# Three more projection panels as seven quarter products, two of them rotated queries and keys

**Profiler page.** One profiled execution on the slowest core, in us unless ns is written; L12 is line 12 of the kernel. 1 busy time (PEld: TensorE's weight loads), 2 busy tenths in 40 slices (PEclk: granted clock), 3 DMA queues, 4 the chain that ended last, 5 costly groups with the idle time before them and its releaser, 6 DMA issues.

```text
span 1870.2 us, 29605 instructions
## 1 busy us (share of the span) xinstructions
PE 1834.9 (98%) x11608; PEld 1019.9 (55%) x11608; DVE 1336.3 (71%) x1727; ACT 1070.9 (57%) x2044; POOL 340.2 (18%) x212
## 2 busy tenths in 40 slices
PE   7999999999999999999999999999999999999998
PEld 4446664445555565556454466544556555555663
DVE  6777687778737788667467877887776478775763
ACT  5785466456435666555368745654664356675541
POOL 0322022211112332000003230221110223320000
PEclk9999999999999999999999999999999999999999
DMA  5224234367435555433423242245663445444441
GB/s 196 91 90 142 91 125 143 111 158 169 136 107 140 152 131 148 128 138 129 131 69 135 72 161 101 103 143 139 167 157 123 141 122 158 124 132 114 158 146 46
DMA packets 171253, 241.59 MB, mean 129 GB/s; under 512 B 136464, under 2 KB 137706, under 8 KB 150634
## 3 DMA queue, kind: packets, MB, share of 16 engines
q1 hardware_dynamic: 171114, 239.69, 43.0%
HBM read 187.15 MB, written 4.26 MB: 102 GB/s over the span
## 4 chain that ended last, share of the span: by engine, by line
PE 72%; DVE 9%; ACT 7%; issue 5%; POOL 3%; SPq 2%; DMA 2%; DVEq 0%; ACTq 0%; POOLq 0%
PE PS L718 71%; DVE X L1642 2%; DVE wsp L1639 1%; ACT wsp L1194 1%; POOL X L2153 1%; DVE M L1639 1%; DMA X<-X 1%; POOL T L2153 1%; POOL Y L2153 1%; DVE Y L1642 1%; SPq L685 1%; ACT X L1283 1%; SPq L617 1%; PE PS L1006 1%; DVE Y L1902 1%
## 5 line engine op out<-in xcount | busy, mean ns | idle before, releaser
L718 PE MATMUL PS<-hT,wsp 128*128 128x512 f16 (+3 forms) x4680 | 994.1, 370 | 6.8 <-DVE wsp L1639 4.8
L718 PEld LDWEIGHTS PS<-hT,wsp 128*128 128x128 f16 x4680 | 450.5, 98 | 509.0 <-issue 13.7
L1639 DVE SCALAR_TENSOR_TENSOR wsp<-stage,wsp 128x2048 f16<-128x2048 f32 (+2 forms) x184 | 349.3, 1902 | 64.8 <-ACT wsp L1194 46.1
L718 PE MATMUL PS<-ys,wsp 128*128 128x512 f16 x1536 | 341.4, 379 | 0.0
L1194 ACT ACTIVATE wsp<-stage 128x2048 f16<-128x2048 f32 x124 | 235.5, 1899 | 17.3 <-PE PS L718 16.8
L718 PEld LDWEIGHTS PS<-ys,wsp 128*128 128x128 f16 x1536 | 149.2, 98 | 173.6 <-issue 3.4
L718 PE MATMUL PS<-wsp,hT 128*128 128x256 f16 x1728 | 193.2, 273 | 0.0
L718 PEld LDWEIGHTS PS<-wsp,hT 128*128 128x128 f16 x1728 | 168.5, 98 | 22.8 <-issue 2.3
L2153 POOL TENSOR_TENSOR X<-X,K 128x1024 f32<-128x1024 f32 x26 | 64.6, 2483 | 460.9 <-DMA X<-X 460.9
L1642 DVE TENSOR_TENSOR X<-X 128x256 f32<-128x256 f32 (+3 forms) x78 | 75.9, 990 | 61.1 <-POOL X L2153 54.2
L1283 ACT ACTIVATE X<-PS 128x512 f32<-128x512 f32 (+1 forms) x88 | 50.9, 592 | 107.8 <-PE PS L718 85.8
(11 more groups left out here) (217 smaller groups left out, 2287.3 us busy)
## 6 DMA issues: line engine op xcount, KB each, us to landing
stage<-panels SPq DMA_DIRECT2D x152, 1024.0 KB, 5.0
X<-X SPq DMA_DIRECT2D x120, 128.0 KB, 2.4
X<-panels SPq DMA_DIRECT2D x8, 1024.0 KB, 4.8
xres<-x SPq DMA_DIRECT2D x8, 512.0 KB, 5.3
Y<-sums SPq DMA_DIRECT2D x8, 512.0 KB, 5.6
M<-sums SPq DMA_DIRECT2D x8, 512.0 KB, 5.6
Y<-T SPq DMA_DIRECT2D x32, 128.0 KB, 2.6
Y<-Y SPq DMA_DIRECT2D x24, 128.0 KB, 3.6
```

The costliest lines, as they stand in the source:

```text
L718: return pe.matmul(o, a, b, start=start, stop=stop, skip_group_check=True)
L1639: return dve.scalar_tensor_tensor(out=o, in0=a, scalar=c, in1=b, op0=op0, op1=op1)
```

**Timings so far.**

- median of 3 runs: 1871.9 us (1870.61 to 1875.15)
- profiled execution: 1872.03 us, span 1870.2 us
- TensorE busy: 1834.9 us, 98%
- VectorE busy: 1336.3 us, 71%
- ScalarE busy: 1070.9 us, 57%
- GpSimd busy: 340.2 us, 18%
- granted TensorE clock, mean: 0.997
- sine product on GpSimd, 128 x 1024, 26 of them: 2.48 us each
- cosine product on VectorE, 128 x 1024, 26 of them: 1.22 us each
- TensorE's waits before the state-space slots, in each layer: 0.7, 0.6 and 1.6 us

**Task.**

```python
def reference(x, pre_norm_g, w_in, b_merge, ..., w_branch, w_out, post_norm_g):   # x: (1, 512, 1024), DEPTH = 2
    cos, sin = _rope_tables(s, HEAD_DIM)
    for l in range(DEPTH):
        h = _rms_norm(x, pre_norm_g[l])
        proj = jnp.einsum('bsd,de->bse', h, w_in[l])
        (xa, ga, z, xbc, dt_raw, qc, kc, vc, gc,
         qd, kd, vd, gd, merge) = _split_columns(proj, IN_SIZES)
        ya = _rglru_branch(xa, ga, ...)
        yb = _ssd_branch(z, xbc, dt_raw, ...)
        yc = _swa_branch(qc, kc, vc, gc, swa_sinks[l], cos, sin)
        yd = _diff_branch(qd, kd, vd, gd, ..., cos, sin)
        ys = jnp.stack([ya, yb, yc, yd], axis=2)
        yproj = jnp.einsum('bsnw,nwd->bsnd', ys, w_branch[l])
        gates = jax.nn.sigmoid((merge + b_merge[l]).astype(jnp.float32)).astype(x.dtype)
        merged = jnp.sum(gates.reshape(bsz, s, N_BRANCH, d) * yproj, axis=2)
        out = jnp.einsum('bsd,de->bse', merged, w_out[l])
        x = x + _rms_norm(out, post_norm_g[l])
    return x

def _apply_rope(x, cos, sin):        # for the queries and keys of yc and yd
    ...
    return jnp.concatenate([x1 * c - x2 * s, x2 * c + x1 * s], axis=-1).astype(x.dtype)

def _diff_branch(...):
    q = _apply_rope(q.reshape(bsz, s, DIFF_HEADS, 2, HEAD_DIM), cos, sin)
    k = _apply_rope(k.reshape(bsz, s, DIFF_HEADS, 2, HEAD_DIM), cos, sin)
    ...
        attn = p[:, :, 0] - lam * p[:, :, 1]
        return jnp.einsum('bhqk,bkhe->bqhe', attn.astype(v.dtype), v)
```

**Change tried.** Panels 44 (first differential queries), 46 (first differential keys) and 66 (merge gates 11) join FAST. For the two rotated ones the combinations C11, C12, C22 and C21 are written scaled into rraw, three by VectorE and one by ScalarE, and the cosine product follows C21 in the next slot; the DMA that swaps rows waits for C21 and C12. Slot 66 is also the end of the last pair of heads, so its turning, its norm and its gating move into the list of a seven-product slot. For all 13 rotated panels the sine product moves from GpSimd to VectorE, where it stands ahead of the addition. The sums of activations of the first two pairs are made one slot earlier (14 and 15 for 15 and 16), and ScalarE's first decays of the state-space mixer stand in the middle of slot 17 and no longer at its end.

```diff
--- before.py
+++ after.py
@@ -86,7 +86,7 @@
 OUT_SPLIT_IN = {SLOT[("br", 12)] + 2 * c: c for c in range(4)}
 
 
-FAST = [SLOT[("mg", i)] for i in (6, 7, 12, 13, 14, 15)]
+FAST = [SLOT[n] for n in (("mg", 6), ("mg", 7), ("qd", 0), ("kd", 0), ("mg", 11), ("mg", 12), ("mg", 13), ("mg", 14), ("mg", 15))]
 FAST_LATE = SLOT[("mg", 12)]
 QUADS = ("B11", "T3", "T2", "B21", "T1", "B22", "T4")
 
@@ -95,7 +95,7 @@
 ROTATED = ("kc", "qc", "qd", "kd")
 SSD_SLOT = [18, 19, 20, 21, 23, 24, 25, 26]
 SSD_END = {22: 0, 27: 1}
-PAIR_AT = {SLOT[("z", 1)]: 0, SLOT[("z", 1)] + 1: 1, SLOT[("qc", 0)]: 2, SLOT[("qc", 1)]: 3}
+PAIR_AT = {SLOT[("z", 0)]: 0, SLOT[("z", 1)]: 1, SLOT[("qc", 0)]: 2, SLOT[("qc", 1)]: 3}
 TURN_OF = {SLOT[("conv", _i)] + (2 if _i == 8 else 1): _i for _i in (8, 0, 2, 4, 6)}
 SWA0 = SLOT[("qc", 0)] + 3
 DIFF0 = SLOT[("qd", 0)] + 5
@@ -125,7 +125,7 @@
     "df_or": 32, "df_s": 32, "df_sq": 4, "df_y": 8, "dt_raw": 1, "dt_taken": 1, "cs_rows": 1, "rows_out": 16, "seg_in0": 64, "seg_in1": 64, "dta_ready": 1, "dve_free": 102,
     "fin_ss": 4, "fin_sum": 4, "first_cols": 2, "first_hi": 2, "first_in": 16, "first_lo": 2, "first_par": 3,
     "first_turned": 1, "gate_ready": 32, "h_hi": 16, "h_lo": 16, "hi_done": 75 + 7 * len(FAST), "lam_e": 2, "lo_done": 75 + 7 * len(FAST),
-    "products": 5 * len(FAST), "held": 3 * len(FAST), "combined": 3 * len(FAST), "fast_gate": 3 * len(FAST), "sums_made": 3 * len(FAST),
+    "products": 5 * len(FAST), "held": 3 * len(FAST), "combined": 3 * len(FAST), "fast_gate": 3 * len(FAST) - 4, "sums_made": 3 * len(FAST),
     "out_in": 64, "out_hi": 4, "out_lo": 4, "pair_chain": 12, "pair_sum": 8, "pair_hi": 4, "pair_lo": 4, "x_kept": 64,
     "load0": 592, "lru_a2": 8, "lru_beta": 4, "lru_bw": 8, "lru_gates": 8, "lru_par": 1, "lru_v": 8, "lru_vv": 8,
     "lru_w": 8, "lru_ww": 8, "lru_y": 8, "m_acc": 24, "m_hi": 8, "m_lo": 8, "out_sq": 8, "pool_chain": 8,
@@ -191,7 +191,8 @@
 
 def gate_of(p, name):
 
-    return 3 * FAST.index(p) + ("C22", "C12", "C11 and C21").index(name) + 1
+    before_it = sum(1 if PANELS[q][0] in ROTATED else 3 for q in FAST if q < p)
+    return before_it + (1 if PANELS[p][0] in ROTATED else ("C22", "C12", "C11 and C21").index(name) + 1)
 
 
 def early_quads(p):
@@ -678,7 +679,11 @@
                         if SSD_END[p - 2] == 0:
                             load_norm(1)
                     if PANELS[p - 2][0] in ROTATED:
-                        sp.wait_ge(s["act_free"], at("act_free", act_frees(2 * (p - 2) + 1), layer))
+                        if p - 2 in FAST:
+                            sp.wait_ge(s["combined"], at("combined", combined_of(p - 2, "C21"), layer))
+                            sp.wait_ge(s["fast_gate"], at("fast_gate", gate_of(p - 2, "C12"), layer))
+                        else:
+                            sp.wait_ge(s["act_free"], at("act_free", act_frees(2 * (p - 2) + 1), layer))
                         if rope_index(p - 2) > 0:
                             sp.wait_ge(s["rope_done"], at("rope_done", rope_index(p - 2), layer))
                         for a, b in ((0, 32), (32, 0), (64, 96), (96, 64)):
@@ -770,7 +775,7 @@
                     b = p % NB
                     tile = 2 * p + u
                     hi, lo = operand(p)
-                    if p - 1 in FAST:
+                    if p - 1 in FAST and PANELS[p][0] != "vd":
                         pe.wait_ge(s["lo_done"], at("lo_done", halves(p) - 1 + u, layer))
                         pe.wait_ge(s["hi_done"], at("hi_done", halves(p) - 1 + u, layer))
                     elif u == 0 and p < OUT0:
@@ -844,6 +849,7 @@
                     product(p, "T3", *summed(3), side, True, False).then_inc(s["products"], 1)
                     pe.wait_ge(s["held"], at("held", held_of(p, "P1"), layer))
                     product(p, "T2", *summed(2), chain, False, False).then_inc(s["products"], 1)
+                    head_turned(p)
                     if i > 0:
                         pe.wait_ge(s["combined"], at("combined", combined_of(FAST[i - 1], "C11"), layer))
                     product(p, "B21", *whole("A12"), single, True, True).then_inc(s["products"], 1)
@@ -1248,10 +1254,16 @@
                         before_it = FAST[FAST.index(p) - 1]
                         of = {"P1": "C11", "P7": "C22", "U1": "C21"}[name]
                         act.wait_ge(s["combined"], at("combined", combined_of(before_it, of), layer))
-                    copy(held(p, name), PS[:, 1 if name == "P7" else 0, 0:PW]).then_inc(s["held"], 1)
+                    copy(held(p, name), PS[:, 1 if name == "P7" else 0, 0:PW], rotation_scale(p)).then_inc(s["held"], 1)
 
                 def fast_tanh(p, which):
 
+                    if PANELS[p][0] in ROTATED:
+                        if which == "C12":
+                            act.wait_ge(s["tile_done"], at("tile_done", 2 * p + 1, layer))
+                            act.wait_ge(s["rope_done"], at("rope_done", rope_index(p), layer))
+                            copy(rraw[:, 1, 0:PW], PS[:, 0, 0:PW], rotation_scale(p)).then_inc(s["fast_gate"], 1)
+                        return
                     i = PANELS[p][1]
                     bias = [halfA[:, A_BM + 2 * i + u:A_BM + 2 * i + u + 1] for u in range(2)]
                     if which == "C12":
@@ -1431,6 +1443,8 @@
                         square(g, c - 1)
                     if p in SSD_SLOT[:-1]:
                         falls(SSD_SLOT.index(p) + 1)
+                    if p + 1 == SSD_SLOT[0]:
+                        falls(0)
                     if p == MIXES_IN:
                         act.wait_ge(s["lam_e"], at("lam_e", 1, layer))
                         act.activation(lsum, lsum, ACT.Exp).then_inc(s["lam_e"], 1)
@@ -1531,8 +1545,6 @@
                     last.then_inc(s["ssd_fall"], 1)
 
                 def after(p):
-                    if p + 1 == SSD_SLOT[0]:
-                        falls(0)
                     if SWA0 + 2 <= p < SWA0 + 10:
                         k = p - 2 - SWA0
                         j, i = divmod(2 * k, 4)
@@ -1718,6 +1730,28 @@
                 def combine(p, which):
 
                     dve.wait_ge(s["held"], at("held", held_of(p, {"C11": "P1", "C22": "P7", "C21": "U1"}[which]), layer))
+                    if PANELS[p][0] in ROTATED:
+                        if which == "C11":
+                            dve.wait_ge(s["rope_done"], at("rope_done", rope_index(p), layer))
+                            if PANELS[p] [0:2] == ("qd", 0):
+                                dve.wait_ge(s["y_lo"], at("y_lo", 16, layer))
+                            dve.wait_ge(s["products"], at("products", product_done(p, "P2"), layer))
+                            g, a, b = rraw[:, 0, 0:PW], PS[:, 4, 0:PW], held(p, "P1")
+                        elif which == "C22":
+                            dve.wait_ge(s["products"], at("products", product_done(p, "P5"), layer))
+                            g, a, b = rraw[:, 1, PW:S], PS[:, 0, 0:PW], held(p, "P7")
+                        else:
+                            dve.wait_ge(s["tile_done"], at("tile_done", 2 * p + 2, layer))
+                            g, a, b = rraw[:, 0, PW:S], PS[:, 1, 0:PW], held(p, "U1")
+                        stt(g, a, rotation_scale(p), b, ALU.mult, ALU.add).then_inc(s["combined"], 1)
+                        if which == "C21":
+                            dve.wait_ge(s["combined"], at("combined", combined_of(p, "C21"), layer))
+                            dve.wait_ge(s["fast_gate"], at("fast_gate", gate_of(p, "C12"), layer))
+                            n = rope_index(p)
+                            dve.wait_ge(s["rope_hi"], at("rope_hi", 2 * n, layer))
+                            dve.wait_ge(s["rope_lo"], at("rope_lo", 2 * n, layer))
+                            link(tt(rcos, rraw, cosT.unsqueeze(1).to_broadcast([P, 2, S]), ALU.mult))
+                        return
                     if which == "C11":
                         dve.wait_ge(s["dve_free"], at("dve_free", dve_frees(2 * p - 1), layer))
                         dve.wait_ge(s["products"], at("products", product_done(p, "P2"), layer))
@@ -1738,6 +1772,8 @@
                         weight_differences(p + 2)
                     combine(p, "C11")
                     combine(p, "C22")
+                    if p in DIFF_END:
+                        middle(p)
                     if p > FAST_LATE:
                         merged_lo(p - 1)
                     if p + 2 in FAST:
@@ -2004,6 +2040,8 @@
                 def rotated(p):
                     if p > 0 and PANELS[p - 1][0] in ROTATED:
                         n = rope_index(p - 1)
+                        dve.wait_ge(s["rope_dma"], at("rope_dma", 64 * (n + 1), layer))
+                        tt(rswap, rswap, sinT.unsqueeze(1).to_broadcast([P, 2, S]), ALU.mult).then_inc(s["rope_sin"], 1)
                         dve.wait_ge(s["rope_sin"], at("rope_sin", n + 1, layer))
```

(16 more changed lines are left out.)

**After the run.** New time over old: 0.9923, so faster.

The changed kernel takes 1858.17 us (median of 4 runs, 1856.79 to 1859.62) against 1872.47 us before in the same comparison: a ratio of 0.9923, 95% interval 0.9905 to 0.9940, or 14 us less. The profiled execution has a span of 1855.0 us against 1870.2 us before; it is the fastest of its four, so the spans lie a little further apart (15.2 us) than the medians (14.3 us).

A forecast was written before the change was run, and what follows sets the result against it. TensorE, busy 98% of the span, was taken to set the end, so time moves by its columns and new gaps: -7.1 + 4.6 + 0.8 - 1.0 - 1.0 = -3.7 us, 1868 us, range 1863 to 1874.

The forecast's parts named there:

- the worth of the sine product: Rotations: 1.22 us on VectorE for 2.48; a 0.68 us wait for stacked keys goes, 1 us saved in all.
- The earlier sums and decays: Ahead of the state-space slots: may take some 1 us from gaps of 0.7 and 1.6 us.
- The columns of seven-product panels: Panels 44, 46 and 66 in two layers: 9.17 us for 10.36 us each, 6 x 1.19 = 7.1 us saved.
- Panel 66: Its slot and panel 67's first tile: gaps of 0.8 and 1.5 us, 2.3 us per layer, 4.6 in all.
- Panel 46 and the late rotation: Panel 46 waits about 0.4 us for its first hold, 0.8 us in all; rotation starts 3.8 us later.
- The first differential scores: Keep about 1 us of slack despite the later rotation; in the slower case they slip 1 us.
- late weights: Panel 47: load behind the late swap of rows; if 3 us late per layer and scores slip, about 1876 us.

**Why the prediction was wrong.**

**The main cause.** Of the 14 us the largest part is the sine product of the rotation, moved from GpSimd to VectorE: alone it brought the kernel before from 1871.7 to 1862.9 us, 8.7 us less. On top of the earlier sums and decays it brought much the same: 1867.7 us with these alone, 1859.8 us with both and no new panel. VectorE works through its list in order, and in the kernel before its addition waited for GpSimd's product, 54.2 us over 26 rotations. In the differential slots the split of weights and the low halves of the attention stand behind that addition, so VectorE ran late. Then came SyncE's transposes late, and behind them the DMA that swaps the next rotation's rows. GpSimd's own low halves of the rotated panel wait for the addition as well, by way of ScalarE, and its normalisation of a finished pair of heads, on which TensorE's turning waits, stands right behind them. One link of it can be read off in slot 53 of both kernels, where cosine product and swap become possible at the same moment. Before:

```profile
630.88 3.90 SPq L617 DMA_TRANSPOSE Y<-Y  x2
631.33 1.23 DVE L1642 TENSOR_TENSOR X<-X,K 128x1024 f32<-128x1024 f32 x1
...
634.89 2.59 SPq L685 DMA_DIRECT2D X<-X  x4
...
639.55 2.35 POOL L2153 TENSOR_TENSOR X<-X,K 128x1024 f32<-128x1024 f32 x1 [16.48 <-DMA X<-X]
...
641.94 1.23 DVE L1642 TENSOR_TENSOR X<-X 128x1024 f32<-128x1024 f32 x1 [5.39 <-POOL X L2153]
...
645.41 4.41 POOL L2153 TENSOR_TENSOR T<-X 64x1024 f16<-64x1024 f32 x2 [3.50 <-ACT X L1283]
...
649.89 1.89 POOL L2153 TENSOR_TENSOR Y<-Y,small 128x1024 f32<-128x1024 f32 x1
...
651.84 1.09 PE L1038 MATMUL PS<-K,Y 128*128 128x128 f32 x8 [2.36 <-POOL Y L2153]
```

After:

```profile
621.13 2.58 SPq L618 DMA_TRANSPOSE Y<-Y  x2
...
624.30 2.47 SPq L690 DMA_DIRECT2D X<-X  x4
624.30 1.23 DVE L1654 TENSOR_TENSOR X<-X,K 128x1024 f32<-128x1024 f32 x1 [2.67 <-ACT X L1295]
...
630.74 1.23 DVE L1654 TENSOR_TENSOR X<-X,K 128x1024 f32<-128x1024 f32 x1 [1.23 <-DMA X<-X]
...
632.00 1.22 DVE L1654 TENSOR_TENSOR X<-X 128x1024 f32<-128x1024 f32 x1
...
635.80 4.35 POOL L2192 TENSOR_TENSOR T<-X 64x1024 f16<-64x1024 f32 x2 [21.49 <-ACT X L1295]
...
640.23 1.90 POOL L2192 TENSOR_TENSOR Y<-Y,small 128x1024 f32<-128x1024 f32 x1
...
642.18 1.09 PE L1044 MATMUL PS<-K,Y 128*128 128x128 f32 x8 [0.60 <-POOL Y L2192]
```

Before, the swap is issued 3.56 us after the cosine product starts, behind transposes that were themselves late; after, it is issued at once. From cosine product to addition it is 10.6 us before and 7.7 us after, and from the addition to TensorE's turning about 10 us in both (9.9 and 10.2). TensorE's wait is 2.36 us and 0.60 us.

Two things made VectorE late, and they are not separated. One is the length of the chain: with the sine product on VectorE but one more VectorE operation of 1.22 us in each rotation, 6.3 of the 8.7 us were lost again (1869.2 us). The other is that VectorE's instructions took longer where GpSimd worked beside them. With the sine product alone moved, VectorE's low halves of 128 x 256 (16 of them) fell from 22.1 to 6.7 us, its 16 normalisations of 128 x 256 from 16.1 to 5.7 us and its additions from 35.1 to 31.9 us, 29 us together. In the run with the longer chain the low halves were back at 18.3 us. So it doesn't show that the length is most of the cause, only that it has a part: one of TensorE's waits before the turning was 1.80 us again for 0.59 us with no slow low halves ahead of it. That slowing can cost much is shown too: with two spare products on GpSimd in each rotation and the chain left short, the kernel took 1888.1 us, more than before the change.

**The step that failed: the worth of the sine product.** It was put at 1.0 us, the two waits of TensorE for stacked keys. The mechanism was named (each rotation gets shorter), but the list of what hangs on it was too short. The prediction let the time move by TensorE's columns and new gaps, since the slots that the change touches run without a gap. That holds for panels 44, 46 and 66, but not for the slots of the differential heads, whose rotations the change touches too. There TensorE had four waits before the turning of head pairs, 7.0 us, of which 4.8 went, and 1.0 us behind an exponential, which went whole. The prediction doesn't mention either. The profile names GpSimd's normalisation as what ended the four waits, and it was late because the rotations ahead of it were. Moved alone, the sine product was worth 8.7 us.

**The earlier sums and decays: right in kind, undersized.** They were put at 1 us, from gaps of 0.7 and 1.6 us. It was the gaps of 0.7 and 0.6 us that closed, in both layers, 2.6 us; the one of 1.6 us stayed. Alone this part of the change brought 1867.7 us for 1871.7 us, between 2 and 7 us less by the interval.

**The columns of seven-product panels: right.** They were put at 1.19 us less in each of six panels, 7.1 us; panel 44 ran at the 1.31 us a product that this rests on, without a gap. With panels 44 and 46 alone as seven products the kernel took 1853.9 us, against 1859.8 us with neither.

**Panel 66: right.** Two gaps were forecast in each layer: 0.8 us before the product T2, which waits for ScalarE's copy of an earlier product, and 1.5 us before the next panel's first tile, which waits for VectorE's gating of the last head pair. The measured gaps are 0.51 and 1.83 us, 2.34 us for 2.3. Each term missed by 0.3 us, and that the misses cancel is luck. The panel costs more than the 1.19 us that it saves: the change without it took 1853.9 us, 2 to 4 us less than with it.

**Panel 46 and the late rotation: right in the main.** A gap of 0.4 us in each layer was forecast and 0.24 us came in one. The first differential scores didn't wait, nor did panel 47, whose late weights were the danger that the prediction named.

**The sum again, from the two traces.** In us: columns -7.1; turning of head pairs -4.8; stacked keys and exponential -2.0; ahead of the state-space slots -3.0 (of which 0.4 came with the sine product); local attention -0.2; new gaps at panels 66 and 46 +4.9. That is -12.2 of the 15.2 us of span. Another 1.7 us is the clock: behind the 2.15 us wait before a turning in the second layer, the kernel before ran a stretch of 5 us at a mean granted clock of 0.66, partly at 1.2 and partly at 2.4 GHz. The columns of these lines are PE, PEld, DVE, ACT and POOL busy with instructions, granted clock, DMA share, GB/s.

```profile
1620.00:1627.00 7.00, 4.85 (x25) 2.12 (x24) 6.53 (x11) 5.97 (x13) 6.22 (x3) 1.00 0.38 88
1627.00:1632.00 5.00, 5.00 (x20) 2.47 (x20) 4.62 (x7) 4.33 (x9) 0.00 (x0) 0.66 0.54 182
```

Twelve matmuls took 4.08 us there instead of 2.59, and the turning itself 0.2 us more. In the changed kernel the wait before that turning is 0.52 us and the clock holds. It also held behind the 2.36 us wait in the first layer of the kernel before, so this part need not come in every execution.

The rest lies where the gaps ahead of the state-space slots closed. The stretch up to the last of them fell from 122.01 us (116.97 to 238.98) to 119.84 us (115.46 to 235.30), 2.17 us, and the three gaps that closed in it are listed with 1.49 us. In the second layer it is 2.17 us for 1.48. That is 1.4 us more than listed. By an estimate from the same trace a part of it is the way in which idle time is counted: a matmul of 512 columns is listed with 0.38 us while the next starts 0.22 us after it, so each closed gap gives back some 0.16 us beyond its listed time, 0.5 us for three.

**What to carry to other kernels.**

The engine that a wait names as its releaser may itself be waiting for a late one. Here it was GpSimd, and the late one was VectorE. Follow the wait back until an engine turns up that stands idle in its own ordered list, and price a shorter link by every wait that hangs on that list, not by the nearest. Taking the sine product out of GpSimd was worth 8.7 us of the end here, though VectorE is far from being the busiest engine, because the idle pieces stood ahead of work that other engines waited for.

Compare also the mean time of the same instructions in both kernels. Three groups of VectorE's instructions got shorter by 29 us in all when GpSimd had less to do beside them, and a list of idle times does not show that.

A cheaper form of a stage (seven products for eight) belongs in slots whose bank and hand-over have slack. Panels 44 and 46 gave their columns; panel 66, at a slot shared with another chain's end, cost about twice what it saved.

**What the runs showed of the hardware.**

GpSimd's product of 128 x 1024 f32 took 2.48 us in the mean where VectorE's took 1.22 us. "Trainium Architecture — The Big Picture", section "The five engines, in one table", of the Trainium skill calls GpSimd twice as slow in streaming elementwise work; the trace agrees.

With two spare products on GpSimd in each rotation, a VectorE product of 1.22 us took 2.09 us where a GpSimd product was under way as it started. It began at 547.04, GpSimd ended at 548.05, and 1.08 us later VectorE was done. In the kernel before, a normalisation by VectorE of 0.35 us took 2.49 us when it started 0.01 us after GpSimd's sine product, and it ended 0.14 us after it (588.62 and 588.48). "SBUF — State Buffer", section "SBUF: two separate sides", of the Trainium skill describes a port pair that one of the two holds for a whole instruction while the other is blocked, for a VectorE instruction with two inputs in SBUF against a GpSimd instruction that reads SBUF. The end 1.08 us after GpSimd's fits a product that hardly advanced until then, by that rule.

Waits of TensorE of about 2.2 us were followed by a lower clock in some places and not in others: after the same wait early in the first layer (2.21 us before, 2.22 us after the change) the stretch from 112 to 117 us had a mean granted clock of 0.66 in one kernel and of 1.00 in the other. TensorE took 4.96 us for the same work in the first and 3.32 us in the second. In the second layer it was the other way round. So one profile can differ by 1.6 us from the next through the clock, with no cause that these traces show.
